# A shared SBUF ring of 10 slots in place of 12, with the weight stream and the row gathers held to a fixed distance behind their own landings

**Profile.** One profiled execution on the slowest core, in us unless ns is written; L12 is line 12 of the kernel. 1 busy time (PEld: TensorE's weight loads), 2 busy tenths in 40 slices (PEclk: granted clock), 3 DMA queues, 4 the chain that ended last, 5 costly groups with the idle time before them and its releaser, 6 DMA issues.

```text
span 373.0 us, 3266 instructions; the slowest of 8 cores (368.9 to 373.0 us)
## 1 busy us (share of the span) xinstructions
PE 217.3 (58%) x1162; PEld 110.0 (29%) x1162; DVE 224.1 (60%) x514; ACT 61.3 (16%) x124; POOL 69.9 (19%) x86
## 2 busy tenths in 40 slices
PE   0535999999694867861155553265326642653275
PEld 0312444433143534421032332133113321332143
DVE  0656999937748520955999685556673444444461
ACT  2167250242320231010200030000120000000012
POOL 3000000000000000472026431343034223436000
PEclk9857999999896987995559776866686568666668
DMA  7999999999999999999999999999999999999981
GB/s 206 298 351 341 328 352 339 340 344 336 329 335 344 348 322 346 333 339 336 339 338 339 342 330 342 341 344 328 326 354 317 349 339 335 340 350 346 310 274 39
DMA packets 17892, 121.12 MB, mean 325 GB/s; under 512 B 2130, under 2 KB 2386, under 8 KB 3924
## 3 DMA queue, kind: packets, MB, share of 16 engines
q0 software_dynamic: 9808, 67.11, 53.2%
q1 hardware_dynamic: 7776, 53.61, 42.7%
q10 hardware_dynamic: 292, 0.19, 0.2%
HBM read 120.64 MB, written 0.26 MB: 324 GB/s over the span
## 4 chain that ended last, share of the span: by engine, by line
DMA 57%; DVE 21%; PE 12%; issue 4%; ACT 3%; POOL 2%; POOLq 0%; DVEq 0%; SPq 0%; ACTq 0%
DMA ring<-uv,row_idx 28%; DMA ring<-stream 20%; DVE ring L583 8%; DMA ring<-uv,half_idx 7%; PE psum L1154 7%; DVE ring L837 3%; DVE ring L630 2%; DMA par_sb<-par 2%; PE psum L925 2%; POOL ring L385 2%; DVE h L608 1%; ACT hT L453 1%; PE psum L949 1%; PE psum L1045 1%; DVE sq L616 1%
## 5 line engine op out<-in xcount | busy, mean ns | idle before, releaser
L1154 PE MATMUL psum<-ring,conv_u 128*64 128x256 f32 x512 | 89.4, 525 | 100.8 <-DVE conv_u L850 98.7
L837 DVE CUSTOM_DVE_ANT_0 ring<-ring,psum 128x1024 f32<-128x1024 f32 x64 | 77.3, 1221 | 66.9 <-DMA ring<-uv,row_idx 64.0
L385 POOL DMA_INDIRECT ring<-uv,row_idx x60 | 58.1, 969 | 262.1 <-DVE row_idx L812 148.0
L1154 PEld LDWEIGHTS psum<-ring,conv_u 128*64 128x64 f32 x512 | 49.7, 193 | 140.4 <-DVE conv_u L850 105.4
L583 DVE CUSTOM_DVE_ANT_0 ring<-ring,silu_c 128x1024 f32<-128x1024 f32 x44 | 52.0, 1222 | 24.2 <-DMA ring<-stream 24.1
L557 ACT ACTIVATE gelu<-dots 128x4 f32<-128x4 f32 (+1 forms) x17 | 3.5, 205 | 161.7 <-DVE dots L837 161.7
L981 PE MATMUL psum<-hT,probs 128*128 128x512 f16 x64 | 16.6, 406 | 4.7 <-ACT hT L453 4.7
L915 PE MATMUL psum<-ring,h_own 128*66 128x512 f32 x32 | 16.1, 650 | 3.1 <-DMA ring<-stream 3.1
L1103 PE MATMUL psum<-ring,own 128*64 128x256 f32 (+1 forms) x96 | 15.7, 486 | 0.7 <-ACT own L529 0.7
L987 PE MATMUL psum<-rows,hT 128*128 128x512 f16 x64 | 15.1, 379 | 0.0
L583 DVE CUSTOM_DVE_ANT_0 ring<-ring,psum 128x1024 f32<-128x1024 f32 x4 | 4.7, 1218 | 12.2 <-PE psum L949 12.2
(11 more groups left out here) (161 smaller groups left out, 249.6 us busy)
## 6 DMA issues: line engine op xcount, KB each, us to landing
ring<-stream SPq DMA_DIRECT2D x48, 1024.0 KB, 22.8
hT<-xT SPq DMA_DIRECT2D x4, 512.0 KB, 13.4
keys_sb<-keys SPq DMA_DIRECT2D x1, 1024.0 KB, 22.5
ring<-uv,row_idx POOLq DMA_INDIRECT x60, 23.3
out<-tmp SPq DMA_DIRECT2D x1, 128.0 KB, 1.7
out<-tmp ACTq DMA_DIRECT2D x1, 128.0 KB, 1.8
ring<-uv,half_idx POOLq DMA_INDIRECT x7, 25.9
par_sb<-par ACTq DMA_DIRECT2D x1, 48.5 KB, 7.3
```

The lines of the kernel that those rows point to most:

```text
L385: pool.indirect_dma_start(out=block(n), out_offset=None, in_=uv, in_offset=bass.IndirectOffsetOnAxis(ap=row_idx[:, g, k:k + 1], axis=0)).t ...
L837: dve.tensor_tensor_reduce(out=w, in0=w, in1=bank(TWIN_BANK, 2), scale=1.0, scalar=0.0, op0=ALU.mult, op1=ALU.add, accum_out=dots[:, n // ...
L1154: ins = pe.matmul(bank(V_BANK[part])[OWN * a:OWN * a + OWN, 0:QUARTER], w_diag[:, b % 2, n - BATCH_OF[b][0], :], w[:, QUARTER * a:QUARTER ...
```

**Starting point.**

| what | value |
|---|---|
| time, median of 3 (lowest to highest) | 373.67 us (373.58 to 374.27) |
| profiled execution: its time, span of its slowest core | 374.81 us, 373.0 us |
| spans of the 8 cores | 368.9 to 373.0 us |
| moved by DMA, mean rate over the span | 121.12 MB, 325 GB/s |
| stream queue, gather queue | 53.61 MB, 67.11 MB |
| busy share: VectorE, TensorE matmul, GpSimd, ScalarE | 60%, 58%, 19%, 16% |
| chain that ended last: DMA, VectorE, TensorE | 57%, 21%, 12% |

**Task.**

```python
mod = (jax.nn.silu(c) @ ada_w[l] + ada_b[l])[:, None, :]
sh1, sc1, g1, sh2, sc2, g2 = jnp.split(mod, 6, axis=-1)
h = rms_norm(x, mix_pre_gain[l]) * (1.0 + sc1) + sh1
y = hybrid_mixer(h, w_in[l], conv_w[l], group_gain[l], w_out[l])
x = x + g1 * rms_norm(y, mix_post_gain[l])
h = rms_norm(x, ffn_pre_gain[l]) * (1.0 + sc2) + sh2
y = peer_ffn(h, peer_wq[l], peer_keys[l], peer_u[l], peer_v[l])
x = x + g2 * rms_norm(y, ffn_post_gain[l])

# peer_ffn, per chunk of tokens: ec are the chosen experts, gcw their gates
a = jnp.einsum("td,thkd->thk", xc, u[ec])
w = (gcw * jax.nn.gelu(a.astype(jnp.float32))).astype(xc.dtype)
return jnp.einsum("thk,thkd->td", w, v[ec])
```

**Patch.** The ring has 10 slots. Stream slot n (from 5 on) waits, besides for its slot, until stream slot n - 5 has landed. Whole-block gather n (from 4 on, up to block 59) waits, besides for its slot, until gather n - 4 has landed. The ring's order of reuse is worked out from the same list of releases, so that now the first 10 gathers go into the last 10 stream slots (6 of `wq`, 4 of GT2).

```diff
-RING = 12
+RING = 10
...
+AHEAD = 4
+STREAM_AHEAD = 5
...
                         sp.wait_ge(s_wused, int(W_SEEN[last]))
+                if n >= STREAM_AHEAD:
+
+                    sp.wait_ge(s_slot[SLOT_OF[n - STREAM_AHEAD]], 16 * TURN_OF[n - STREAM_AHEAD])
                 sp.dma_start(ring[:, SLOT_OF[n], :], stream[n]).then_inc(s_slot[SLOT_OF[n]], 16)
...
                     pool.wait_ge(s_vacc, n - RING + 1)
+                if AHEAD <= n < SPLIT:
+
+                    pool.wait_ge(s_gath[(n - AHEAD) % RING], 16 * ((n - AHEAD) // RING + 1))
                 if n < SPLIT:
                     pool.indirect_dma_start(out=block(n), out_offset=None, in_=uv,
```

**Outcome.** New time over old: 1.004, so close to no change.

In its first 16 executions the changed kernel took 375.32 us (median; 373.55 to 377.76), beside 373.69 us for the kernel before: ratio 1.004, 95% interval 1.0025 to 1.0055. The first set is slower clear of the noise, by 0.4%; the second cannot be told from no change.

What follows compares the result with a forecast made beforehand. The prediction took the DMA engines to bound the kernel, at share 1.00 and 340 GB/s. It summed 373.7 + 1 us of partly idle DMA at the hand-over to 374.7 us, and predicted 374.6 us, range 372.0 to 378.0.

Steps and rivals of the forecast that it cites:

- The step that carried the sum: Hand-over: ten gathers leave 7.1 MB, lasting until 194 us; eleventh gather not before 193.1 us; 0 to 3 us partly idle.
- The size: Partly idle DMA at the hand-over: 0 to 3 us, say 1 us, giving 373.7 + 1 = 374.7 us.
- within 0.2%: Whole kernel: the outcome of a time within 0.2% of the kernel before, chance 0.34.
- The waits were free: Steady state: four gathers or five stream slots under way, 12 us and 15 us of work; no idle DMA, no gain.
- The strongest way to the other side: Shorter queues share memory more evenly: 340 to 343 GB/s, about 3 us less, 370.7 us; faster by over 0.2%: chance 0.24.
- One term: Early stream: with two slots fewer it may lose some tenths of a microsecond more.
- the DMA engines bound this kernel: Around the hand-over: DMA share 1.00 at 340 GB/s, so the end moves only if engines idle or their rate changes.

Runs made afterwards that it cites:

- the second set: The changed kernel (ten slots, both waits) run again later beside the kernel before: 373.64 us beside 373.59 us, ratio 1.0013 (0.9991 to 1.0034).

**Why the prediction was right.**

**The main cause.** With ten slots, the first ten gathers and the rest of the weight stream are moved before TensorE gives back the first block, so on some cores the DMA queue runs dry around 193 us. On the slowest core after the change the share fell from 1.01 to 0.50, 0.45 and 0.74 in three successive microseconds. With the gathers given twelve slots and the stream left at ten, the time was that of the kernel before (ratio 1.000, 0.9982 to 1.0018); with nine gather slots and all twelve for the stream it was 378.70 us, 1.23% above it. So the dry stretch comes from the number of slots that the gathers have; at ten slots its cost in time is about the size of the spread between executions.

**The step that carried the sum held.** The prediction laid out 153 to 194 us: 6.8 MB moved in the first 20 us, half of it stream, 7.1 MB of gathers left for ten slots, gone at 194 us, and the eleventh gather not before 193.1 us. After the change the slowest core issued it at 192.9 us and ran dry at about 193.5 us. With twelve slots the same count ends at 200 us, and nothing is lost. The count was made on one core, the one whose release (193.1 us) was the latest of the eight before the change (189.3 to 193.1 us). So it fits the late cores; that most cores would lose nothing, it did not say.

**The release did not move with the ring.** It hangs on the landing of the last weight slot of the stream (GT2), which VectorE must reduce before it chooses the second group of experts and takes the first dot products. On the slowest core before the change VectorE waited for that slot until 173.30 us, and took the first dot product twelve microseconds later:

```profile
173.30 1.23 DVE L583 CUSTOM_DVE_ANT_0 ring<-ring,silu_c 128x1024 f32<-128x1024 f32 x1 [3.87 <-DMA ring<-stream]
...
185.27 1.22 DVE L837 CUSTOM_DVE_ANT_0 ring<-ring,psum 128x1024 f32<-128x1024 f32 x1
```

The gather behind the first released block followed at 193.12 us, 17.45 us after the end of the reduction. On all 48 cores of six profiled executions (before, three with ten slots, two with nine) this distance is 17.4 to 17.7 us. So it is a race of two things: the MB that may be requested before the release, and the landing of the last stream slot plus a chain of fixed length on VectorE, ScalarE and TensorE. While stream and gathers were both under way, each got about half of the rate. From 155 to 170 us the gather queue (q0) and the stream queue (q1) moved (packets, MB, share of the engines' time), on the slowest core before:

```profile
q0 software_dynamic: 337, 2.51, 50.6%
q1 hardware_dynamic: 375, 2.70, 48.6%
```

and on the slowest core after, with at most four gathers under way:

```profile
q0 software_dynamic: 337, 2.52, 52.0%
q1 hardware_dynamic: 340, 2.41, 46.7%
```

The Trainium skill, "DMA: Bandwidth & Descriptors" (Queues, rings and completion order), says that an engine takes packets from its queues in turn; the near halves agree with that. A shorter gather queue hardly changed the gathers' share, which fits the waits not having changed the race.

**The size was right in the mean and is not one number.** The prediction gave 0 to 3 us, "say 1"; the two sets of executions gave 0.4% (1.5 us) and 0.13% (0.5 us). The 1 us was chosen within its range and not worked out, so its closeness is partly luck, and the second set alone would fall under the prediction's "within 0.2%". Three executions with ten slots were profiled (two with the waits on earlier landings, one without), 24 cores. Ten slots cost nothing on a core that issued the eleventh gather before 191.2 us (18 cores: 7.82 to 8.21 MB from 186 to 210 us, as before the change). The four that came after 192.0 us moved 0.4 to 1.0 MB less than the mean of before (8.03 MB), 1.3 to 3 us at 338 GB/s; two in between moved 0.1 and 0.3 MB less. The time is that of the slowest core, so a late core costs time only where it ends last. That was so in one of the three: after the change the two late cores were the slowest (372.8 and 372.2 us). In the other two another core ended last, in one of them a core that had moved 8.02 MB and had the lower granted clock of 0.77. So how much of the 0.4% is the dry hand-over, and how much the other spread of the cores, is not shown at ten slots; that such a stretch costs time is shown at nine. What makes a core late is the landing of that last stream slot; why it lands later in one execution than in another was not followed up.

**The waits were free, as predicted.** A gather landed after 11.7 us in place of 23.3, and from 210 to 340 us the cores moved 44.04 MB in the mean, before 44.07. With twelve slots and the waits the ratio was 0.9987 (0.9971 to 1.0003); with nine gather slots the waits made no difference (1.0123 with, 1.0128 without). Four gathers under way held the rate here as well as seven or eight (23.3 us at 338 GB/s).

**The strongest way to the other side did not come.** The prediction's rival was that shorter queues raise the rate from 340 to 343 GB/s and end 3 us earlier. The rate of the steady part stayed at 339 GB/s (44.07 MB in 130 us before, 44.04 after).

**One term was not seen.** The prediction added that the early stream, with two slots fewer, may lose some tenths of a microsecond: with the stream in ten slots and the gathers in twelve nothing could be measured, within 0.18% (0.7 us).

**What to carry to other kernels.**

Where one ring serves two streams of transfers, count two things at the hand-over: the bytes that can be requested before the second consumer gives back its first slot, and the time of that release. In the steady part nine, ten and twelve slots moved the same 43.9 to 44.1 MB from 210 to 340 us; here it was the hand-over that set the ring's size. A margin of a microsecond there shows as a loss on some cores in some executions, so look at every core and not only at the slowest, and make the dose larger (here nine slots) to see the effect clear of the spread.

**What was not expected of the hardware.**

A core's 340 GB/s at a DMA share of 1.00 is not the most that its engines can do. After the change core 4 ran dry (188, 90 and 115 GB/s in the three microseconds from 193 us), and in the last of these and the next its neighbour core 5 moved 434 and 401 GB/s at the same share:

```profile
195.00:196.00 1.00, 0.38 (x4) 0.31 (x6) 0.93 (x5) 0.00 (x0) 0.76 (x1) 1.00 1.02 434
196.00:197.00 1.00, 1.00 (x14) 0.64 (x12) 0.90 (x6) 0.00 (x0) 0.38 (x1) 1.00 0.96 401
```

A single microsecond proves little: core 7 of the kernel before reached 434 GB/s in one as well (213 to 214 us). Over four microseconds, from 195 to 199 us, cores 4 and 5 had

```profile
195.00:199.00 4.00, 2.57 (x24) 1.48 (x22) 3.52 (x15) 0.20 (x1) 2.39 (x3) 1.00 0.87 281
195.00:199.00 4.00, 3.38 (x32) 2.21 (x32) 3.76 (x15) 0.00 (x0) 2.08 (x2) 1.00 1.05 416
```

Core 1, late as well, and core 0 beside it had 299 and 416 GB/s, and cores 2, 3, 6 and 7 had 315 to 334. No core of the kernel before or after moved more than 373 GB/s in any four microseconds between 210 and 340 us. In the other two profiled executions with ten slots the neighbours of the late cores 3 and 5 moved 403 and 422 GB/s from 195 to 199 us. So "the DMA engines bound this kernel" was not exact: what bounds a core is shared with a neighbour, and part of what a dry core leaves goes to the core beside it, while the slowest core sets the time. The two pairs moved 697 and 715 GB/s in that stretch, beside 678 (twice 339) in the steady part. The Trainium skill, "HBM Reference" (Specifications (TRN2)), says that the two cores of a pair share the bandwidth of one memory domain, and gives about 425 GB/s for a core that streams alone. The 416 GB/s come near that figure, though the neighbour was not idle.
